# The first attention of a hybrid block on one core, regrouped with keys on partitions and its query tiles in reverse order

## What was changed

The attention of the first block, with the compressed branch taken in, works on 16 units of one branch and one tile of 128 queries, 8 heads each, in blocks of 128 keys. Queries and keys are stored as a rounded part and a rest: Q has the two stacked on 128 partitions, KK has the rounded key twice, KL the rest of the key and four rows of ones. The projection makes them with copies on ScalarE and subtractions on VectorE, and the sum of the rotation moves to GpSimd, with two buffers instead of four. The row maxima come from one rounded product for each head; they are transposed, and four rows of QR bring them, negated, into the scores by the ones of KL. Scores come out with keys on partitions, four heads side by side, the mask added by a product with the identity; exp goes straight into the product with the values, whose 65th column is ones and gives the row sum. Query tiles go from the last to the first for the three branches that share queries, and from the first to the last for the indexed one. Of the 24 modulation tiles 16 stand in the compression and 8 in the attention. The first weights of w_out are loaded during the attention, and the refill's first loads are issued when the rows are turned.

```diff
...
-ROTATED = [("q_n", 8), ("q_d", 8), ("ks", 2), ("kw", 2), ("k_d", 2), ("qi", 4), ("ki", 1)]
+ROTATED = [("q_n", 8), ("q_d", 8), ("qi", 4)]
+KEY_AT = dict(ks=0, kw=2, k_d=4)
+KI_AT, N_KEYS = 6, 7
...
-    X, XS, A = (room[:, i * 4 * SEQ:(i + 1) * 4 * SEQ].rearrange("p (q n) -> p q n", q=4) for i in range(3))
+    X, XS = (room[:, i * 4 * SEQ:(i + 1) * 4 * SEQ].rearrange("p (q n) -> p q n", q=4) for i in range(2))
+    A, sq = (room[:, i * 2 * SEQ:(i + 1) * 2 * SEQ].rearrange("p (q n) -> p q n", q=2) for i in (4, 5))
...
+            def stack(i):
+                for n in tiles(i, rotated):
+                    name, h = COL_TILES[n]
+                    r = A[:, n % 2]
+                    act.wait_ge(turned, rotated.index(n) + 1)
+                    if name in HEAD_AT:
+                        at = HEAD_AT[name] + h
+                        nc.scalar.activation(Q[0:HD, at, :], r[0:HD], ACT.Copy)
+                        last = nc.scalar.activation(Q[HD:P, at + 1, :], r[HD:P], ACT.Copy)
+                    elif name == "ki":
+                        last = nc.scalar.activation(KK[:, KI_AT, :], r, ACT.Copy)
+                    else:
+                        for g in range(GROUPS):
+                            for half in range(2):
+                                last = nc.scalar.activation(KK[half * HD:(half + 1) * HD, KEY_AT[name] + g, :], r[g * HD:(g + 1) * HD], ACT.Copy)
+                    last.then_inc(stacked, 1)
...
+            nc.gpsimd.memset(KL[HD:HD + 4, 0:KI_AT, :].bitcast(F32), 1.0).then_inc(key_ones, 1)
+            pool.wait_ge(key_ones, 1)
+            nc.gpsimd.memset(Vx[:], 1.0).then_inc(key_ones, 1)
...
                 for n in tiles(i, rotated):
                     q = n % 4
                     pool.wait_ge(ring.drained, s0 + i + 3)
-                    if n - 4 in rotated:
-                        pool.wait_ge(turned, rotated.index(n - 4) + 1)
-                    nc.gpsimd.tensor_tensor(A[:, q], X[:, q], cos[:], ALU.mult)
+                    if n - 2 in rotated:
+                        pool.wait_ge(split_done, rotated.index(n - 2) + 1)
+                    nc.gpsimd.tensor_tensor(A[:, n % 2], X[:, q], cos[:], ALU.mult)
                     pool.wait_ge(swapped[q], 64 * len([m for m in rotated if m <= n and m % 4 == q]))
                     nc.gpsimd.tensor_tensor(XS[:, q], XS[:, q], sin[:], ALU.mult).then_inc(crossed, 1)
+                    pool.wait_ge(crossed, rotated.index(n) + 1)
+                    nc.gpsimd.tensor_tensor(A[:, n % 2], A[:, n % 2], XS[:, q], ALU.add).then_inc(turned, 1)
         @block.vector
...
+            def split(i):
                 for n in tiles(i, rotated):
-                    q = n % 4
                     name, h = COL_TILES[n]
-                    dve.wait_ge(crossed, rotated.index(n) + 1)
-                    for half in range(1 if name == "ki" else 2):
-                        r = slice(half * HD, (half + 1) * HD)
-                        last = nc.vector.tensor_tensor(QKT[:, HEAD_AT[name] + h + half, :], A[r, q], XS[r, q], ALU.add)
-                    last.then_inc(turned, 1)
+                    r = A[:, n % 2]
+                    dve.wait_ge(stacked, rotated.index(n) + 1)
+                    if name in HEAD_AT:
+                        at = HEAD_AT[name] + h
+                        nc.vector.tensor_tensor(Q[HD:P, at, :], r[0:HD], Q[0:HD, at, :].bitcast(F32), ALU.subtract)
+                        last = nc.vector.tensor_tensor(Q[0:HD, at + 1, :], r[HD:P], Q[HD:P, at + 1, :].bitcast(F32), ALU.subtract)
+                    elif name == "ki":
+                        last = nc.vector.tensor_tensor(KL[:, KI_AT, :], r, KK[:, KI_AT, :].bitcast(F32), ALU.subtract)
+                    else:
+                        for g in range(GROUPS):
+                            half, at = slice(g * HD, (g + 1) * HD), KEY_AT[name] + g
+                            last = nc.vector.tensor_tensor(KL[0:HD, at, :], r[half], KK[half, at, :].bitcast(F32), ALU.subtract)
+                    last.then_inc(split_done, 1)
...
-def compress(c, T, kcmpT, vbd, dram):
+def compress(c, T, KKc, KLc, Vc, dram, share):
...
+                share.load_conditions(sp)
+                share.ada.load_small(sp)
+                for i in range(len(share.tiles)):
+                    share.load(sp, i)
             @block.tensor
             def _(pe):
...
+                nc.scalar.activation(KKc[:].rearrange("p g c -> p (g c)"), c.PS[:, 6, 0:GROUPS * CMP_PAD], ACT.Copy).then_inc(kmoved.sem, 1)
...
+                ch.mark(nc.vector.memset(KLc[HD:HD + 4].bitcast(F32), 1.0))
+                ch.link(nc.vector.memset(Vc[:], 1.0))
+                share.vector(dve, ch, 0)
                 dve.wait_ge(added.sem, 1)
...
                         last.then_inc(added.sem, 1)
-                dve.wait_ge(silu_done.sem, 4)
-                for ht in range(HT):
-                    last = nc.vector.tensor_copy(rep[:, ht], hid[:, 1, ht, :, None, :].to_broadcast([P, GROUPS, PER_GROUP, CMP_PAD]))
-                last.then_inc(rep_done.sem, 1)
+                for i in range(1, len(share.tiles)):
+                    share.vector(dve, ch, i)
                 dve.wait_ge(silu_done.sem, 5)
                 nc.vector.reduce_sum(ss[:], sq[:], AX_X).then_inc(summed.sem, 1)
                 dve.wait_ge(rooted.sem, 1)
@@ -904,97 +958,18 @@
...
-def gate_and_compressed(c, P1, O, QKT, kcmpT, vbd, gates, dram):
...
-def index_scores(c, P1, QKT, scores, tri, sc_at, dram):
+                nc.vector.tensor_scalar(Vc[0:CMP_PAD, :, 0:HD], c.PS[0:CMP_PAD, 5, 0:GROUPS * HD].rearrange("p (g d) -> p g d", g=GROUPS),
+                                        valid[:], None, ALU.mult)
+                dve.wait_ge(kmoved.sem, 1)
+                ch.link(nc.vector.tensor_tensor(KLc[0:HD].rearrange("p g c -> p (g c)"), c.PS[0:HD, 6, 0:GROUPS * CMP_PAD],
+                                                KKc[0:HD].rearrange("p g c -> p (g c)").bitcast(F32), ALU.subtract))
+def index_scores(c, rows, Q, KK, KL, scores, tri, sc_at, dram):
...
-                    nc.tensor.matmul(c.PS[:, n % 4, 0:keys], QKT[:, HEAD_AT["qi"] + h, t * P:(t + 1) * P],
-                                     QKT[:, HEAD_AT["ki"], 0:keys], start=True, stop=True).then_inc(scored.sem, 1)
+                    tok = slice(t * P, (t + 1) * P)
+                    half = slice(HD * (h % 2), HD * (h % 2) + HD)
+                    q = HEAD_AT["qi"] + h
+                    nc.tensor.matmul(c.PS[:, n % 4, 0:keys], Q[:, q, tok], KK[:, KI_AT, 0:keys], start=True, stop=False)
+                    nc.tensor.matmul(c.PS[:, n % 4, 0:keys], Q[half, q, tok], KL[half, KI_AT, 0:keys], start=False, stop=True
+                                     ).then_inc(scored.sem, 1)
...
+def attend_first(c, sb, rows, O, Q, KK, KL, KKc, KLc, Vx, Vc, scores, sc_at, tri, dram, share):
...
+    nc = c.nc
+    units = [FirstUnit(t, b) for t in range(QT - 1, -1, -1) for b in ("cmp", "sel", "win")] + [FirstUnit(t, "dsa") for t in range(QT)]
+    n_units = len(units)
+    rounds_at = [3, 8, 8, 2, 6, 6, 2, 4, 4, 1, 2, 2]
+    rounds = [(t, r) for t in range(1, QT) for r in range(TOPK // 8)]
+    names = ("rowed", "maxed", "turned", "moved", "copied", "spread", "scored", "expd", "weighed", "finished", "added", "tabs", "rounded", "gated", "z_ready", "picked")
+    rowed, maxed, turned, moved, copied, spread, scored, expd, weighed, finished, added, tabs, rounded, gated, z_ready, picked = (
+        c.tally("af_" + x).sem for x in names)
+    QR = sb("qr", [P, 3, HEADS, P], F32R)
...
+    first, row_first = [0], [0]
+    for u in units:
+        first.append(first[-1] + GROUPS * u.tiles)
+        row_first.append(row_first[-1] + u.row_items)
+    items = [(i, g, kt) for i, u in enumerate(units) for g in range(GROUPS) for kt in range(u.tiles)]
...
+    with nc.Block() as block:
+        @block.sync
+        def _(sp):
+            sp.dma_start(negeye[:], dram["neg_eye"]).then_inc(tabs, 16)
+            sp.dma_start(cneg[:], dram["cmp_neg"]).then_inc(tabs, 16)
+            for i in range(n_units):
+                share.load(sp, i)
+            ring = Ring(c)
+            ring.load_ahead(sp, c.step, cols_step(ring, dram["w_out"], ALL_TILES))
+        @block.tensor
+        def _(pe):
+            def row(i, j):
+                u = units[i]
+                tok = slice(u.t * P, (u.t + 1) * P)
+                wait_bank(pe, "row", i, j)
+                b = bank("row", i, j)
+                if u.branch == "cmp":
+                    for h in range(HEADS):
+                        last = nc.tensor.matmul(c.PS[:, b, h * CMP_PAD:(h + 1) * CMP_PAD], Q[:, u.head0 + h, tok], KKc[:, h // PER_GROUP, :],
+                                                start=True, stop=True)
+                else:
+                    last = nc.tensor.matmul(c.PS[:, b, 0:u.keys], Q[:, u.head0 + j, tok], KK[:, u.kv + j // PER_GROUP, 0:u.keys],
+                                            start=True, stop=True)
```

(298 more changed lines are left out.)

252 lines of the change are left out of this document (83 added, 169 removed).

## What the kernel has to compute

```python
def masked_softmax(s, mask):
    s = jnp.where(mask, s.astype(jnp.float32), NEG)
    p = jax.nn.softmax(s, axis=-1)
    return jnp.where(mask, p, 0.0)

# hybrid_layer: 512 tokens, width 1024, heads of 64; 8 query heads and 2 groups of keys in each branch
kc_cmp = rope(rms_norm(compress(kc), gain), cmp_pos)          # 31 compressed keys, likewise vc_cmp
o_cmp, p_cmp = compressed_branch(qn, kc_cmp, vc_cmp)
o_sel = selected_branch(qn, ks_r, vs, sel_idx)                # 16 blocks of 64 asked for, 8 there are
o_win = window_branch(qn, kw_r, vw)                           # window of 512
o_nsa = g[..., 0:1] * o_cmp + g[..., 1:2] * o_sel + g[..., 2:3] * o_win
o_nsa = o_nsa.reshape(B, S, NSA_WIDTH) * jax.nn.silu(z_n)
o_dsa = dsa_branch(qd, kd, v_d, qi_r, ki_r, wi)               # top 128 keys of relu(qi.ki) * wi, causal
o_dsa = o_dsa.reshape(B, S, DSA_WIDTH) * jax.nn.silu(z_d)
mixed = jnp.concatenate([o_nsa, o_dsa], axis=-1)
return x + jnp.einsum('bsc,cd->bsd', mixed, w_out)
```

## The kernel as it stood

| what | value |
|---|---|
| time, median of 3 runs | 3452.38 us (3448.64 to 3458.38) |
| the profiled execution's own time | 3458.97 us |
| its span | 3457.2 us |
| TensorE busy over the span | 3204.6 us (93%) |
| TensorE weight loads | 2697.9 us (78%) |
| VectorE | 1824.3 us (53%) |
| ScalarE | 831.1 us (24%) |
| GpSimd | 45.7 us (1%) |
| mean granted TensorE clock | 0.924 |

### One profiled run, no edit

The page is one execution under the profiler, slowest core; times in us unless marked ns, Lnnn a source line. Parts: engine busy times, 40 slices in busy tenths (PEclk is TensorE's granted clock), DMA queues, the critical chain, the costliest instruction groups (busy, mean ns, idle before and its releaser), DMA issues. The chain is left out here.

```text
span 3457.2 us, 41971 instructions
## 1 busy us (share of the span) xinstructions
PE 3204.6 (93%) x17506; PEld 2697.9 (78%) x17506; DVE 1824.3 (53%) x2739; ACT 831.1 (24%) x1106; POOL 45.7 (1%) x32
## 2 busy tenths in 40 slices
PE   7967999799999978989999999999999988899998
PEld 6755566688888867567888888788888775589996
DVE  4644974475563644553544533664645455554434
ACT  3203222431121222223211112321211223132222
POOL 1210000000000000000000000000000000000000
PEclk9975575899999989989999999999999998899999
DMA  5321110434242313021323321343432210233331
GB/s 143 92 75 43 49 43 31 134 110 143 87 127 80 111 41 86 4 66 52 113 91 91 100 69 56 97 122 98 123 120 88 83 55 16 66 95 93 92 89 58
DMA packets 340270, 288.35 MB, mean 83 GB/s; under 512 B 12720, under 2 KB 315440, under 8 KB 339120
## 3 DMA queue, kind: packets, MB, share of 16 engines
q1 hardware_dynamic: 340144, 286.64, 27.8%
HBM read 279.79 MB, written 2.10 MB: 82 GB/s over the span
## 5 line engine op out<-in xcount | busy, mean ns | idle before, releaser
L1849 PE MATMUL PS<-x_hi_f,w_lo 128*128 128x258 f32 (+2 forms) x2560 | 622.3, 324 | 0.0
L1849 PE MATMUL PS<-x_lo_f,w_hi 128*128 128x258 f32 (+2 forms) x2560 | 622.0, 324 | 0.0
L1849 PE MATMUL PS<-x_hi_f,w_hi 128*128 128x258 f32 (+2 forms) x2560 | 620.9, 323 | 0.8 <-DVE w_lo L1895 0.8
L1849 PEld LDWEIGHTS PS<-x_hi_f,w_hi 128*128 128x128 f32 x2560 | 395.4, 189 | 43.9 <-issue 1.4
L1849 PEld LDWEIGHTS PS<-x_hi_f,w_lo 128*128 128x128 f32 x2560 | 395.3, 189 | 42.0
L1849 PEld LDWEIGHTS PS<-x_lo_f,w_hi 128*128 128x128 f32 x2560 | 393.2, 189 | 40.5
L1862 ACT ACTIVATE w_hi<-w_raw 128x2048 fp32r<-128x2048 f32 x131 | 250.1, 1909 | 498.7 <-PE PS L1849 496.6
L1849 PE MATMUL PS<-hid_hi_f,w_hi 128*128 128x512 f32 x1232 | 341.7, 347 | 1.1 <-DVE hid_lo_f L1915 1.1
L1849 PE MATMUL PS<-hid_hi_f,w_lo 128*128 128x512 f32 x1232 | 341.3, 347 | 0.0
L1849 PE MATMUL PS<-hid_lo_f,w_hi 128*128 128x512 f32 x1232 | 338.9, 345 | 0.0
L1895 DVE TENSOR_TENSOR w_lo<-w_raw,w_hi 128x2048 fp32r<-128x2048 f32 x131 | 299.7, 2287 | 35.2 <-ACT w_hi L1862 35.2
(11 more groups left out here) (299 smaller groups left out, 4274.9 us busy)
## 6 DMA issues: line engine op xcount, KB each, us to landing
w_raw<-in_w_ffn_dram SPq DMA_DIRECT2D x240, 512.0 KB, 5.1
sq_f<-in_w_ada_dram SPq DMA_DIRECT2D x120, 512.0 KB, 3.5
w_raw<-in_w_in_dram SPq DMA_DIRECT2D x46, 512.0 KB, 5.1
ada_room<-in_w_ada_dram SPq DMA_DIRECT2D x24, 512.0 KB, 3.5
w_raw<-in_w_out_dram SPq DMA_DIRECT2D x24, 512.0 KB, 5.2
w_raw<-in_w_ffn_dram SPq DMA_DIRECT2D x32, 384.0 KB, 3.8
ada_s<-in_conditions_dram SPq DMA_DIRECT2D x4, 1024.0 KB, 5.2
hT<-hT SPq DMA_DIRECT2D x56, 64.0 KB, 2.0
```

Of the source, the lines that this page charges most:

```text
L1849: last = nc.tensor.matmul(c.PS[:, 4 * q + 2 * w + m, 0:e - a], wt, xt[:, a:e], start=first, stop=end)
```

## Timing with the edit

Run time stayed within half a per cent, down by 0.27%.

The new kernel took 3443.84 us (median of 7, 3437.8 to 3446.4) against 3455.81 us for the kernel before (median of 7): a ratio of 0.9973, 95% interval 0.9961 to 0.9985. It is faster by 0.3%, about 9 to 12 us, where 94 us were forecast. The profiled execution's span is 3439.9 us against 3457.2 us.

What follows compares the result with a forecast made beforehand. TensorE was taken to bound the old attention loop; the new one, 146 us of TensorE plus VectorE waits, was put at 192 us for 280. Sum: 3452 - 88 + 2 - 8 = 3358 us, range 3320 to 3392 us.

Steps and rivals of the forecast that it cites:

- the sum of TensorE's time in the loop: New attention loop of 68 key blocks: score, value, row and small products together 146 us of TensorE.
- 180 rounded score products: Attention loop: products of 512 columns, 0.21 us at clock 0.96, estimated 0.34 at 0.59, 61 us.
- 272 value products, full precision: Attention loop: exp rows with values, read as 1.91/8 = 0.24 us, estimated 0.20 each here, 54 us.
- 96 row products, some 60 small ones: Attention loop: rounded row products for the maxima, and small ones, together some 31 us of TensorE.
- scaled all durations to 0.59: Attention loop: product times estimated at 0.59, the old loop's mean granted clock in 337 to 606 us.
- 24 us of VectorE's top-k rounds in the open: Attention loop: of some 57 us of rounds before VectorE empties the row products' two banks, 24 us not hidden.
- the 46 forecast: Attention loop waits: 24 us top-k rounds, 12 first maxima, 10 between score, exp and values.
- the projection ended 4.8 us later: Ahead of the loop: the projection's longer rotation was to add 9 us.
- the compression took 19.5 us more: Ahead of the loop: 16 modulation tiles at 3.4 us, with two buffers, lengthen the compression by about 27 us.
- the old compressed branch: Ahead of the loop: this branch, at 279.9 to 307 us in the old kernel, goes.
- 8 were forecast: Behind the loop: w_out's weights and the refill come earlier, 8 us off.
- The rival in the prediction: Attention loop a serial chain at half clock, 304 us for 280, whole 3470 us; slower by over 0.3%: 0.03.

## Looking back

### Why the prediction was wrong

The prediction said 3358 us, with 88 us off in the attention loop, the stretch from its first product to the first transpose of its rows; the kernel took 3443.84 us and the loop gave 3.8 us. The step that failed is the sum of TensorE's time in the loop: 146 us were forecast, 246 us came.

**The main cause of the small gain: TensorE has 100 us more work in the new loop than the sum gave it, because its value products (exp rows times values) take two instructions each, and because the loop runs at half clock almost throughout, with value products of only 66 columns for each weight load.** The terms of the sum, in us; the last column is the time from each start to the next in the trace, without the waits:

| term | forecast, at a clock of 0.59 | the same at 0.50 | measured |
|---|---|---|---|
| 180 rounded score products | 61 | 72 | 81 |
| 272 value products, full precision | 54 | 64 | 110 |
| 96 row products, some 60 small ones | 31 | 37 | 56 |
| sum | 146 | 172 | 246 |

**The value products were counted once, and take two instructions each: 46 us, the largest term.** The prediction read 1.91 us for eight instructions as eight products; in a unit with four tiles of keys they were four. The new loop has 544 such instructions, not 272, at 0.195 us each in its full blocks. Made from rounded operands, one instruction each, they cut the loop from 276.6 to 235.3 us at an unchanged clock of 0.51, and the kernel to 3402.15 us.

**The clock was taken over from the old loop: 26 us.** The prediction scaled all durations to 0.59, the old mean. The old loop had 59 us at 0.94 and 0.91 of full speed; the new one is at 0.51 on average, with TensorE 97% busy at 0.50 in its last 59 us. With only the width of the value products raised from 66 to 128 columns the mean clock in the loop rose to 0.77, the loop fell from 276.6 to 229.0 us and the whole kernel to 3391.62 us, though TensorE had more to stream. The old kernel with only its width lowered from 128 to 64 columns lost its stretches at full clock, its loop grew from 280.4 to 307.4 us and the whole from 3452.13 to 3482.72 us. That a width of 64 or 66 columns costs these stretches is shown from both sides. It is not all that counts, as the old loop with 128 columns ran 71 us at 0.50 with TensorE always busy; how the chip counts is not shown. No run has rounded and wider value products together, so the two gains of 41 and 48 us can't be added.

**The other products were sized too small: 28 us.** The row products, for the maxima, hold TensorE for 0.47 us each, 45 us for the 96, and the small ones take 11 us, where 31 us were put for both. A score product takes 0.45 us, where 0.34 at 0.59, that is 0.40 at 0.50, was put.

**The waits were judged about rightly.** The prediction put 24 us of VectorE's top-k rounds in the open; with the rounds left out the loop fell by 18.4 us. All waits of the loop, 276.6 - 246.4 = 30 us, were less than the 46 forecast: 16 us the other way.

**Ahead of the loop the parts were right, but one was missing.** In the two profiled executions the projection ended 4.8 us later (9 forecast; on the mean of all traces 8), the compression took 19.5 us more (27 forecast), the old compressed branch gave 28.8 us (27 forecast) and the wait for the conditions 8.4 us (7 forecast). The products of the index scores were put at no change; their 24 instructions took 14.8 us at a clock of 0.50 instead of 8.75 us at 1.00, 6.1 us more. Together 6.8 us were won where 2 lost were forecast, or 3.4 us on the mean of all traces. With all modulation tiles back in the loop the stage ahead of it shrank by 16.4 us and the loop grew by 19.2 us: the move is about even. From the turning of the rows to the product with w_out 4.9 us were won where 8 were forecast; with w_out's early load undone that stretch was 15.7 us, for 14.1 with it, so the early weights are worth 1.6 us of it. That the earlier refill is the rest was not tested alone.

**The rival in the prediction**, a serial chain of maxima, transposes and spread that would take 304 us at 4.3 us a block, is out: a block takes 2.88 us, TensorE was busy for 244 of 272 us, and without the top-k rounds for 246 of 254 us.

### What to carry to other kernels

Count TensorE's instructions in the trace for one unit of the source before a duration is taken from them, as a full-precision product was two here. Take no mean clock from a loop for one with other instructions: look for the stretches where it rose and ask whether the products that ran there survive the change. Where a tuned loop sits at half clock with TensorE always busy, try wider products for the same weights as well as fewer instructions, and expect the engine behind (VectorE's maxima here, 23 to 47 us of waits) to take part of the gain.

### What the runs showed of the hardware that was not expected

- A loop can be faster with more columns to stream: value products of 128 instead of 66 columns, with 876 instructions in either case, went with a block of 1.52 us instead of 2.88 us, and with a granted clock of 0.77 on average instead of 0.51. The unchanged score products of 512 columns held TensorE for 0.23 us instead of 0.43.
- TensorE busy for 57.2 of 59 us, and in the narrowed old loop for 47 of 47 us, stayed at a granted clock of 0.50, that is at 1.2 GHz; so did the unchanged old loop, with products of 128 columns, for 71 of 71 us. A busy share near 1 in the profile was not enough here to bring the full clock.
- A full-precision product of 128x128 weights was two instructions in the trace, one from rounded operands was one: 480 and 240 instructions for the same 240 products.
